# A pair's two bias rows interleaved element by element, in a hybrid attention block on eight cores

## The diff under test

The two heads of a pair stand in turn, element by element: the host lays rows out as (pair, 384, 2), and the tiles become `bias_a[P, CTX, 2]` and `bias_b[P, NEAR, 2]`. A shifted bias of a pair is then one transfer whose partition step is two elements, with 128 packets of 2 KB. DVE's additions read one head of it, with a step of two elements (8 bytes). POOL's mask addition takes both heads at once, 128 x 512. The far mask is stored twice in turn in HBM and loaded by one transfer of 3 KB per partition; the rows of `ext_sb` stand on 8 partitions instead of 16, and DVE makes them in two instructions, one for each head. The waits count one transfer where they counted two.

```diff
     rel = 2 * P - 1 - np.arange(EXT)
-    return rel_bias_a[:, np.clip(rel, -REL_CLIP, REL_CLIP) + REL_CLIP], t5_bias[t5_bucket(-rel)].T
+    rows = rel_bias_a[:, np.clip(rel, -REL_CLIP, REL_CLIP) + REL_CLIP], t5_bias[t5_bucket(-rel)].T
+    return [r.reshape(PAIRS, 2, EXT).transpose(0, 2, 1) for r in rows]
...
-    return bass.AP(ap.tensor, ap.offset, [*[list(d) for d in ap.ap], [0, CHUNK]])
+    return bass.AP(ap.tensor, ap.offset, [*[list(d) for d in ap.ap], [0, 2 * CHUNK]])
...
-        bias_a = sb("bias_a", [P, 2, CTX])
-        bias_b = sb("bias_b", [P, 2, NEAR])
+        bias_a = sb("bias_a", [P, CTX, 2])
+        bias_b = sb("bias_b", [P, NEAR, 2])
...
         def load_bias(eng, near, mixer, m, loaded):
-            for a in range(2):
-                row = (ext_rows if mixer == A else rows_b)[2 * m + a]
-                shifted = bass.AP(row.tensor, row.offset, [[1, P], [1, NEAR]])
-                eng.dma_start(near[:, a], shifted).then_inc(loaded, 16)
+            row = (ext_rows if mixer == A else rows_b)[m]
+            shifted = bass.AP(row.tensor, row.offset, [[2, P], [1, 2 * NEAR]])
+            eng.dma_start(near.rearrange("p n a -> p (n a)"), shifted).then_inc(loaded, 16)
...
-                    for a in range(2):
-                        sp.dma_start(bias_a[:, a, :FAR], far_mask).then_inc(masks_ready, 16)
+                    sp.dma_start(bias_a[:, :FAR, :], far_mask).then_inc(masks_ready, 16)
...
-                        out=probs_halves, in0=S, in1=bias_a[:, a].rearrange("p (h n) -> p h n", h=2), scale=-1.0,
+                        out=probs_halves, in0=S, in1=bias_a[:, :, a].rearrange("p (h n) -> p h n", h=2), scale=-1.0,
...
-                            out=probs_halves[:, a, :NEAR], in0=S[:, a, :NEAR], in1=bias_b[:, a], scale=-1.0,
+                            out=probs_halves[:, a, :NEAR], in0=S[:, a, :NEAR], in1=bias_b[:, :, a], scale=-1.0,
...
-                    nc.vector.tensor_scalar(ext_sb[:, :], rows_a_sb[:, :], rows_a_sb[:, 0:1], None, ALU.subtract)\
-                        .then_inc(ext_made, 1)
+                    for a in range(2):
+                        last = nc.vector.tensor_scalar(ext_sb[:, :, a], rows_a_sb[:, :, a], rows_a_sb[:, 0, a:a + 1], None,
+                                                       ALU.subtract)
+                    last.then_inc(ext_made, 1)
...
-                    pool.wait_ge(bias_a_loaded, 2 * 16 * (s[1] + 1))
-                    for a in range(2):
-                        last = nc.gpsimd.tensor_tensor(by_chunk(bias_a[:, a, FAR:]), by_chunk(bias_a[:, a, FAR:]),
-                                                       each_for_chunk(near_sb[:, A]), ALU.add)
-                    last.then_inc(bias_a_ready, 1)
+                    pool.wait_ge(bias_a_loaded, 16 * (s[1] + 1))
+                    nc.gpsimd.tensor_tensor(by_chunk(bias_a[:, FAR:, :]), by_chunk(bias_a[:, FAR:, :]),
+                                            each_for_chunk(near_sb[:, A]), ALU.add).then_inc(bias_a_ready, 1)
```

More of the change, by code:

```diff
@@ L426, in each_for_chunk @@
 def each_for_chunk(ap):
-    return bass.AP(ap.tensor, ap.offset, [*[list(d) for d in ap.ap], [0, CHUNK]])
+    return bass.AP(ap.tensor, ap.offset, [*[list(d) for d in ap.ap], [0, 2 * CHUNK]])
 def by_chunk(ap):
-    return ap.rearrange("p (c n) -> p c n", n=CHUNK)
+    return ap.rearrange("p (c n) a -> p c (n a)", n=CHUNK)
 def build(nc, ext_rows, x_t, x_own, gain, final_gain, weights, rows_a, rows_b, sinks, far_mask, near_mask,
@@ L505, in build @@
         square_sum = sb("square_sum", [P, 2, CTX], where=here)
-        ext_sb = sb("ext_sb", [HEADS, EXT], where=here)
+        ext_sb = sb("ext_sb", [PAIRS, EXT, 2], where=here)
         assert here[0] <= sig_end
@@ L515, in build @@
         here = [p_at]
-        rows_a_sb = sb("rows_a_sb", [HEADS, EXT], where=here)
+        rows_a_sb = sb("rows_a_sb", [PAIRS, EXT, 2], where=here)
         assert here[0] <= p_end
@@ L704, in load_bias @@
         def load_bias(eng, near, mixer, m, loaded):
-            for a in range(2):
-                row = (ext_rows if mixer == A else rows_b)[2 * m + a]
-                shifted = bass.AP(row.tensor, row.offset, [[1, P], [1, NEAR]])
-                eng.dma_start(near[:, a], shifted).then_inc(loaded, 16)
+            row = (ext_rows if mixer == A else rows_b)[m]
+            shifted = bass.AP(row.tensor, row.offset, [[2, P], [1, 2 * NEAR]])
+            eng.dma_start(near.rearrange("p n a -> p (n a)"), shifted).then_inc(loaded, 16)
         def load_bias_a(eng, m):
-            load_bias(eng, bias_a[:, :, FAR:], A, m, bias_a_loaded)
+            load_bias(eng, bias_a[:, FAR:, :], A, m, bias_a_loaded)
         def load_bias_b(eng, m):
-            load_bias(eng, bias_b, B, m, bias_b_loaded)
+            load_bias(eng, bias_b[:, :, :], B, m, bias_b_loaded)
         @block.sync
@@ L756, in _ @@
                     sp.dma_start(ident[:, :], ident_in).then_inc(ident_ready, 16)
-                    sp.dma_start(rows_a_sb[:, :], rows_a).then_inc(rows_ready, 16)
+                    sp.dma_start(rows_a_sb[:, :, :], rows_a).then_inc(rows_ready, 16)
             for g in range(AT_STEPS):
@@ L762, in _ @@
                     sp.dma_start(near_sb[:, :, :], near_mask).then_inc(masks_ready, 16)
-                    for a in range(2):
-                        sp.dma_start(bias_a[:, a, :FAR], far_mask).then_inc(masks_ready, 16)
+                    sp.dma_start(bias_a[:, :FAR, :], far_mask).then_inc(masks_ready, 16)
                 if g == HEAD.index(("own", 6)):
                     sp.wait_ge(ext_made, 1)
-                    sp.dma_start(ext_rows, ext_sb[:, :]).then_inc(ext_stored, 16)
+                    sp.dma_start(ext_rows, ext_sb[:, :, :]).then_inc(ext_stored, 16)
                 if g == HEAD.index(("own", 7)):
@@ L1559, in _ @@
                 pool.wait_ge(k_zeroed, a + 1)
-            pool.wait_ge(masks_ready, 16 * 3)
+            pool.wait_ge(masks_ready, 16 * 2)
             for s in SCORES:
                 if s[0] == "b_scores":
-                    pool.wait_ge(bias_b_loaded, 2 * 16 * (s[1] + 1))
-                    for a in range(2):
-                        last = nc.gpsimd.tensor_tensor(by_chunk(bias_b[:, a]), by_chunk(bias_b[:, a]),
-                                                       each_for_chunk(near_sb[:, B]), ALU.add)
-                    last.then_inc(bias_b_ready, 1)
-                elif s[2] == 0:
-                    pool.wait_ge(bias_a_loaded, 2 * 16 * (s[1] + 1))
-                    for a in range(2):
-                        last = nc.gpsimd.tensor_tensor(by_chunk(bias_a[:, a, FAR:]), by_chunk(bias_a[:, a, FAR:]),
-                                                       each_for_chunk(near_sb[:, A]), ALU.add)
-                    last.then_inc(bias_a_ready, 1)
+                    pool.wait_ge(bias_b_loaded, 16 * (s[1] + 1))
+                    nc.gpsimd.tensor_tensor(by_chunk(bias_b[:, :, :]), by_chunk(bias_b[:, :, :]),
+                                            each_for_chunk(near_sb[:, B]), ALU.add).then_inc(bias_b_ready, 1)
+                elif s[2] == 0:
+                    pool.wait_ge(bias_a_loaded, 16 * (s[1] + 1))
+                    nc.gpsimd.tensor_tensor(by_chunk(bias_a[:, FAR:, :]), by_chunk(bias_a[:, FAR:, :]),
+                                            each_for_chunk(near_sb[:, A]), ALU.add).then_inc(bias_a_ready, 1)
             pool.wait_ge(final_gain_ready, 16 * OUT_BLOCKS)
@@ L1656 @@
         far_mask, near_mask = masks(core)
+        far_mask = np.repeat(far_mask[:, :, None], 2, 2)
         arrays = {"x_t": x_t, "x_own": context[OWN:], **shared, "far_mask": far_mask, "near_mask": near_mask,
@@ L1664 @@
     out = nc.dram_tensor("out", (P, D_MODEL), F32, kind="ExternalOutput").ap()
-    ext_rows = nc.dram_tensor("ext_rows", (HEADS, EXT), F32, kind="Internal").ap()
+    ext_rows = nc.dram_tensor("ext_rows", (PAIRS, EXT, 2), F32, kind="Internal").ap()
     build(nc, ext_rows, *args, out)
```

## What the kernel has to compute

```python
def chunked_relbias_attention(q, k, v, rel_table):      # mixer A: 16 heads, 9 chunks of 64 keys
    rel, valid = band_geometry(nc, A_PREV)              # rel = query_pos - key_pos
    idx = np.clip(rel, -REL_CLIP, REL_CLIP) + REL_CLIP
    bias = rel_table[:, idx].astype(jnp.float32)        # one number per head and distance
    sc = jnp.einsum('bcqhd,bckhd->bhcqk', qc, kb).astype(jnp.float32)
    sc = sc + bias[None, :, None]
    sc = jnp.where(valid[None, None, :, None, :], sc, NEG)
    p = jax.nn.softmax(sc, axis=-1).astype(v.dtype)
    ...
def sliding_window_sink_gqa(q, k, v, t5_table, sinks):  # mixer B: 16 heads, 2 chunks of keys
    bias = jnp.transpose(t5_table[bucket], (2, 0, 1)).astype(jnp.float32)
    sc = sc + bias[None, :, :, None]
    m = jnp.maximum(jnp.max(sc, axis=-1, keepdims=True), sink)
    ...
def reference(x, norm_gain, w_in, rel_bias_a, t5_bias, sinks_b, w_branch_a, w_branch_b, w_out, final_gain):
    h = rmsnorm(x, norm_gain)
    proj = h @ w_in
    ...
    u_a = (jax.nn.silu(z_a) * att_a) @ w_branch_a
    u_b = (jax.nn.silu(z_b) * att_b) @ w_branch_b
    mixed = jax.nn.sigmoid(g_a) * u_a + jax.nn.sigmoid(g_b) * u_b
    x = x + mixed @ w_out
    return rmsnorm(x, final_gain)
```

## Where the time went without the edit

| what | us |
|---|---|
| runs of the kernel before | 604.31, 588.21, 589.32 (median 589.32) |
| the profiled execution, device time | 584.9 |
| its span, first to last instruction, core 7 (slowest) | 583.1 |
| PE busy on core 7 | 566.1 |
| DVE busy on core 7 | 433.2 |
| ACT busy on core 7 | 355.6 |
| POOL busy on core 7 | 64.0 |

### Its profile

How to read it: one execution, slowest core, us unless ns; L and a number is a source line. 1 busy time by engine, 2 the same in 40 slices (tenths; PEclk the granted TensorE clock), 3 DMA queues, 4 the chain that set the end, 5 groups by cost and what they waited for, 6 DMA issues and landing times.

```text
span 583.1 us, 8302 instructions; the slowest of 8 cores (573.9 to 583.1 us)
## 1 busy us (share of the span) xinstructions
PE 566.1 (97%) x3170; PEld 504.9 (87%) x3170; DVE 433.2 (74%) x565; ACT 355.6 (61%) x466; POOL 64.0 (11%) x57
## 2 busy tenths in 40 slices
PE   7999999999999999999989999999999999999994
PEld 7888889989898999989879989988999889878874
DVE  3988466876778777777947886666777667599985
ACT  5856435776558565575635765466655557467775
POOL 0655401000201000002000201000000000000012
PEclk8999999999999999999989999999999999999998
DMA  8987546568568675858585557877787966899992
GB/s 230 330 267 225 138 135 193 192 209 266 180 159 261 169 224 174 262 127 262 144 262 174 188 185 238 280 218 258 242 276 226 287 236 225 287 314 342 338 332 82
DMA packets 42151, 133.19 MB, mean 228 GB/s; under 512 B 5088, under 2 KB 9600, under 8 KB 41984
## 3 DMA queue, kind: packets, MB, share of 16 engines
q1 hardware_dynamic: 37792, 128.47, 68.7%
q10 hardware_dynamic: 4320, 4.20, 4.2%
HBM read 131.58 MB, written 1.07 MB: 227 GB/s over the span
## 4 chain that ended last, share of the span: by engine, by line
PE 79%; DMA 8%; DVE 6%; issue 3%; ACT 3%; POOL 0%; SPq 0%; ACTq 0%; DVEq 0%
PE ps L873 26%; PE ps L812 16%; PE ps L813 16%; PE ps L814 16%; DMA raw<-weights_in 5%; DVE w_lo L687 4%; PE ps L922 2%; DMA bias_b<-rows_b_in 1%; ACT w_hi L682 1%; PE ps L982 1%; DMA raw_once<-weights_in 1%; PE ps L989 1%; PE ps L942 1%; PE ps L955 0%; DVE sig L1478 0%
## 5 line engine op out<-in xcount | busy, mean ns | idle before, releaser
L687 DVE TENSOR_TENSOR w_lo<-raw,w_hi 128x1024 fp32r<-128x1024 f32 (+1 forms) x205 | 256.7, 1266 | 79.8 <-ACT w_hi L682 76.7
L682 ACT ACTIVATE w_hi<-raw 128x1024 fp32r<-128x1024 f32 (+1 forms) x205 | 214.0, 1055 | 117.2 <-PE ps L814 51.5
L812 PE MATMUL ps<-w_hi,x_hi 128*128 128x512 f32 x336 | 133.7, 398 | 2.0 <-DVE w_lo L674 2.0
L813 PE MATMUL ps<-w_lo,x_hi 128*128 128x512 f32 x336 | 132.0, 393 | 0.0
L814 PE MATMUL ps<-w_hi,x_lo 128*128 128x512 f32 x336 | 131.9, 392 | 0.0
L873 PE MATMUL ps<-x_hi,w_hi 128*128 128x320 f32 x384 | 88.7, 312 | 1.0 <-DVE w_lo L687 1.0
L873 PE MATMUL ps<-x_lo,w_hi 128*128 128x320 f32 x384 | 88.0, 310 | 0.0
L873 PE MATMUL ps<-x_hi,w_lo 128*128 128x320 f32 x384 | 87.8, 310 | 0.0
L812 PEld LDWEIGHTS ps<-w_hi,x_hi 128*128 128x128 f32 x336 | 63.6, 189 | 13.9 <-DVE w_lo L674 2.1
L814 PEld LDWEIGHTS ps<-w_hi,x_lo 128*128 128x128 f32 x336 | 63.5, 189 | 13.8
L813 PEld LDWEIGHTS ps<-w_lo,x_hi 128*128 128x128 f32 x336 | 63.5, 189 | 11.4 <-issue 0.2
(11 more groups left out here) (151 smaller groups left out, 695.0 us busy)
## 6 DMA issues: line engine op xcount, KB each, us to landing
raw<-weights_in SPq DMA_DIRECT2D x204, 512.0 KB, 5.8
raw_late<-weights_in SPq DMA_DIRECT2D x20, 512.0 KB, 12.4
x_land<-x_t_in SPq DMA_DIRECT2D x16, 320.0 KB, 9.0
bias_a<-ext_rows ACTq DMA_DIRECT2D x14, 128.0 KB, 5.2
bias_b<-rows_b_in ACTq DMA_DIRECT2D x14, 128.0 KB, 3.9
raw_once<-weights_in SPq DMA_DIRECT2D x3, 512.0 KB, 6.7
residual<-x_own_in SPq DMA_DIRECT2D x1, 1024.0 KB, 20.5
raw<-weights_in SPq DMA_DIRECT2D x2, 256.0 KB, 6.8
```

The costliest lines, as they stand in the source:

```text
L682: nc.scalar.activation(w_hi[:, g % SPLIT, part], raw_piece(g)[:, part], ACT.Copy).then_inc(hi_ready, 1)
L687: nc.vector.tensor_tensor(w_lo[:, g % SPLIT, part], raw_piece(g)[:, part], w_hi[:, g % SPLIT, part].bitcast(F32), ALU.subtract).then_inc(l ...
L812: nc.tensor.matmul(out_ap, s_hi, m_hi, start=first, stop=False, skip_group_check=shared)
L813: nc.tensor.matmul(out_ap, s_hi, m_lo, start=False, stop=False, skip_group_check=shared)
```

## Forecast, written ahead of the run

PE, busy 566.1 of 583.1 us, was taken as the bound. Savings of 0.4 us at 272 us and 0.5 at 295 us gave 582.2 on core 7; put on the median 589.32, that forecast 588.4, range 583 to 593.

## Timing with the edit

The kernel now needs 0.76% less time.

| | before | after |
|---|---|---|
| runs, us | 604.31, 588.21, 589.32, 588.72, 588.72, 588.98 | 582.93, 585.31, 585.28, 602.02, 583.80, 601.75 |
| median, us | 588.85 | 585.29 |
| the profiled execution, device time | 584.9 | 582.93 |
| its span, slowest core | 583.1 (core 7) | 581.1 (core 2) |

The ratio is 0.9924 [0.9906, 0.9943], some 0.8% or 4.5 us less: a small gain, clear of the noise, and too small to be called faster at 2%. In the runs of over 600 us some of the cores had a lower granted clock from start to end, and the ratio leaves these slow runs out, while the medians hold them. The forecast was 588.4 in 583 to 593.

The account below looks back on a forecast made before the run.

Parts of the forecast that it names:

- the first rival: PE's stop at 295 us shortens enough that its clock stays up: 3.8 us more gained, median 584.6; chance 0.2.
- The late weight at 295 us: ACT's awaited weight piece lands 0.5 us sooner, cutting PE's stop from 2.6 to 2.1 us; bounds 0 and 0.8.
- ACT gains nothing there, and 14 fewer issues (5.7 us of queue time) are hidden: Bias issues on ACT's queue, about 0.41 us each, run beside the exponential, so dropping them saves ACT nothing.
- The DMA time of a pair: Bias pair's time on each DMA engine falls from 1.63 to 1.07 us; queue 10's share to about 2.9%.
- The third rival: Biases land no sooner; only the second issue's 0.41 us is gained, 295 us unchanged: 589.0; chance 0.16.
- estimate of 6%: Alternative DMA gain from fewer unaligned starts: some 6%, 0.1 us a pair, making the total saving 0.5 us, not 0.9.
- The landing and DVE's wait: Bias pair complete 0.9 us sooner; on core 7 flight 7.93 to about 7.0, DVE's wait 4.2 to about 3.3.
- PE's 0.4 us behind it: PE's idle time at 272 us on core 7, behind DVE's bias wait, goes: 0.4 us gained.
- DVE's strided reads: DVE reading biases at a two-element step costs no change; upper bound 12.8 us of DVE in all.
- The second rival: DVE reads slower with the step: 0.57 us per L1402, PE delayed at six places, median 593.4; chance 0.12.
- POOL: One mask addition of 128 x 512 replaces two of 128 x 256: taken as 0, within -0.1 to +0.2 us.
- L1453, SP, the masks and the store: Split DVE instruction at 45 us, three fewer SP transfers, same mask bytes, possibly longer store: no effect.

Follow-up runs that it names:

- e8: The kernel before with one transfer (1 KB packets) for a pair's bias in mixer B only; median 585.89 us, ratio 0.9996.
- e7: The kernel before with only mixer A's pair 5 bias load moved behind mixer B's last exponential; median 582.86 us, ratio 0.9938.
- e1: The kernel before with one transfer of 256 packets of 1 KB per bias pair, tiles unchanged; 580.8 us by neighbouring cores, 2.9 under before.
- e4: The changed kernel with mixer A's pair 5 bias load moved from 287 us to 322 us; 579.3 us by neighbouring cores.
- e6: The changed kernel with a tiny second transfer issued behind each later pair's bias; median 583.04 us, ratio 0.9942.
- e5: The changed kernel measured again, unchanged, beside the kernel before; median 583.23 us, ratio 0.9946.

## Review

### Why the prediction was right, and where it failed

*The direction and the range* held: 585.29 us lies in 583 to 593, within 2% of before. The medians differ by 3.6 us and the ratio makes it 4.5, where the forecast had 0.9: four to five times as much. That the number is in the range is owed to the room left for the first rival, 584.6 at a chance of 0.2, which is the nearest of the recorded times; the forecast's own working doesn't give it.

*The late weight at 295 us* was the right place with the wrong size, and it is the larger of the two misses. The DMA time was to take 0.5 us off the wait, with bounds of 0 and 0.8. With two transfers against one, PE's stop is shorter by 0.9 us a core and the clock gives back 0.7. The weights in flight there land 1.2 us sooner (7.8 us on the mean core of the kernel before, 6.6 of the one after), more than the upper bound of 0.8. The text had seen that the clock was at stake (1.65 us) and left it to the first rival, whose reason against, "0.5 us is little of a wait of 3.02", stood on the DMA term.

*"ACT gains nothing there, and 14 fewer issues (5.7 us of queue time) are hidden"* is the step that failed outright, though it is worth less. It priced all issues by one place where two took 0.82 us. On the same core, at 243 us, two took 1.70, and on core 2 they took 2.93. With the table above the right term is up to 1.3 us at 252 us on the cores with long issues, and 0.35 us a core on the mean of the kernel before.

*The DMA time of a pair*, 1.63 to 1.07 us, isn't seen in the place where the prediction looked for it: queue 10's share has the same mean, 4.3 and 4.4%, not 2.9%. The third rival took an unchanged share as the sign that the biases land no sooner. The share is unchanged and they do land sooner, so it was no sign of that, and the rival's 589.0 does not follow. The prediction's estimate of 6%, worked out from the Trainium skill's "DMA: Bandwidth & Descriptors", section "How a descriptor splits into AXI transactions", isn't to be seen in the share either: 6% of 4.3% is 0.26%, less than the cores differ by, so the share neither shows nor excludes it.

*The landing and DVE's wait* moved as said and more: pair 5's bias is complete 6.7 us behind its issue where it was 8.0, and DVE's waits for `bias_b` went from 5.0 to 3.0 us on the mean core, where 0.9 was expected of each. PE's 0.4 us behind it was to be had at most on a core that stops there: core 5 idled for 1.78 us in 235 to 275 us, and no core of after for over 0.29. But e8, which shortens the same waits, shows that the median has nothing of it.

*DVE's strided reads* at no price: right, 818 and 476 ns. The second rival, slower than before, is out; the rule of the Trainium skill's "Advanced Engine Details and Errata", section "SBUF Cachelines", with two hits in each 16-byte line, agrees with these rows.

*POOL* at 0, in -0.1 to +0.2: it is 1.04 us for 1.22, just outside, in a place without effect. *L1453, SP, the masks and the store*: nothing, as said.

### What to carry to other kernels

An issue on a compute engine's queue is free only as long as the work behind it can wait; here PE felt two issues only beyond 1.61 us. Look at the longest issues on every core, not at the median, and at the engine's idle time put down to "issue". A wait for a weight can need another transfer to come about: moving one bias load by 35 us gave as much as the new layout (e7), and in the changed kernel the time was 1.5 +- 0.7 us under e1's (579.3 for e4, beside 580.8). Change the number of transfers, their packet size and their place one at a time, and look at the flights of the transfers beside them: the time alone would have hidden that the weights land sooner in the kernels with packets of 2 KB.

### What the runs showed of the hardware that was not expected

The second of two transfers of 128 packets, issued back to back on ACT's queue among the weights, took 0.44 to 2.57 us to issue where the first takes 0.33 to 0.38; a tiny second transfer (16 x 16 bytes, e6) took 0.44 to 2.00. One with as many bytes as both, of 128 or 256 packets, never took over 0.42 on that queue. The queue's share of DMA time was the same for packets of 2 KB and twice as many of 1 KB (4.4 and 4.3%), while 512 KB pieces of weights in flight beside them landed after 6.6 us instead of 7.7 to 8.1. And not every stop of over 2 us is followed by a fall of the clock: e1's core 5 stood for 2.03 us and had 0.98 and 0.91 in the two windows, e5's core 0 stood for 2.49 us and kept 1.00.
